# Copying key/value caches from DRAM to DRAM: three copies of 61 to 65 KB pieces become six copies of 4 KB rows

## The chip, the cores and the metric

The kernel runs on one core of one Trainium2 chip. The metric is the device time of one execution in microseconds (us), as the median of three runs. The core's engines are TensorE (PE; PEld is its weight load), VectorE (DVE), ScalarE (ACT), GpSimd (POOL) and SyncE (SP). Transfers run on 16 DMA engines that all of the core's queues share. A transfer that POOL starts goes over the queue that the profile calls q0 (software); one that SP or ACT starts goes over a hardware queue, SP's being q1.

## The reference

One layer of a decoder is computed for a prompt (1024 positions) and for 8 sample sequences of 8 new positions each. Of the many outputs three matter here: the key/value caches of the sample sequences, moved on by 8 rows.

```python
DIL_GROUPS = ((128, 1), (512, 4), (2048, 16))
PAST_LEN = 1024                       # caches hold 128, 512 and 1024 rows
...
for gi, (win, dil) in enumerate(DIL_GROUPS):
    buf = caches[gi][layer]           # (8, 128 | 512 | 1024, 2, 8, 64) float32
    n_prev = buf.shape[1]
    k_all = jnp.concatenate([buf[:, :, 0], k[:, :, gi]], axis=1)
    v_all = jnp.concatenate([buf[:, :, 1], v[:, :, gi]], axis=1)
    ...
    n_all = k_all.shape[1]
    kv_s[gi].append(jnp.stack([k_all[:, n_all - n_prev:], v_all[:, n_all - n_prev:]], axis=2))
```

So the first n_prev - 8 rows of each new cache are rows 8 onwards of the old one, unchanged. One row is 2 x 8 x 64 floats, 4 KB. Of each of the 8 sequences 120, 504 and 1016 rows are copied: 52.5 MB in all. Nothing in the program reads the copies.

## The kernel before

The program is a row of phases, each a block in which every engine has its own instruction stream, in the order in which it is written; streams meet through semaphores. The prompt's attention (`prompt_attn`) is one phase. It goes four times through the loop over `s` (`SP` = 4), each time for two of the eight head slots. Below, "step 0" to "step 3" are these four.

In a step PE multiplies the input with three slices of w_in (`ri` 0, 1, 2: values, keys, queries; 9 tiles each), then works through 32 attention units `u` (16 of kind N, then 16 of kind R). A slice of w_in arrives in `raw` in two halves of four DMAs (`load`, L223), is rounded by ACT (`split_w`, L290), and the remainder is taken by DVE (L360, which counts `w_lo_done`). The first slice of the next step, `load(s + 1, 0)`, is split by ACT and DVE at `u == 8` of this step: ACT comes to that instruction in its stream and waits there, although the units behind it need nothing of it. PE takes its next probabilities from ACT (L309).

SP's stream in a step: the second and third slices of this step; the store of the values (L240) and rows of the value caches (`keep_rows`, L231 to the prompt's caches, L233 to the last 8 rows of the samples' caches); the load of `vP` (L243); the same rows of the keys, six DMAs; then `load(s + 1, 0)`, eight DMAs; three stores of the new positions (L252); and the exchange of the softmax statistics over DRAM (L263 to L269), whose last load DVE awaits in `combine(s)` (L403), which stands in the next step or, for step 3, at the phase's end. The rows of the keys that `keep_rows` writes go out in pieces of 512 bytes: for the three groups 1, 4 and 8 tiles of 128 rows, and 64 rows of the samples each.

POOL's stream in a step: wait until all weights of the step are split (`w_lo_done` at 6s + 6), issue the three cache copies for sequences 2s and 2s + 1 (L277), wait for `at_done` (ACT has the step's result in `attS`, which happens some tiles into the next step), and store `attS` to `s_att` (L282). ACT waits for that store (`att_out`) before it splits the second slice of the next step. The wait for the copies themselves (`cache_moved`) stands at the program's very end (L2196).

Of the kernel before, what the change touches and what calls it, by code (L numbers as in the profile page):

```python
# [20 lines left out]
DB, DS = 8, 8  # L21
# [4 lines left out]
SLOTS, HD, NG = 8, 64, 3  # L26
AW = SLOTS * HD
ATT_W = NG * AW
SP = SLOTS // 2
GROUPS = ((128, 1), (512, 4), (2048, 16))  # L30
PREV = (128, 512, 1024)
# [85 lines left out]
def prompt_attn(nc, io, k):  # L117
# [38 lines left out]
    with ExitStack() as c:  # L156
# [115 lines left out]
        @block.gpsimd  # L272
        def _(pool):
            for s in range(SP):
                pool.wait_ge(w_lo_done, s * 6 + 6)
                for g, name in enumerate(("cache_kv_w128", "cache_kv_w512", "cache_kv_w2048")):
                    pool.dma_start(  # L277
                        io[f"o_kv{g}_sample"][0, :, :PREV[g] - DS].rearrange("(s b) (x r) w s2 e -> s b x (r w s2 e)", b=DB // SP, x=8)[s],
                        io[name][0, :, DS:].rearrange("(s b) (x r) w s2 e -> s b x (r w s2 e)", b=DB // SP, x=8)[s]
                    ).then_inc(k["cache_moved"], 16)  # L280
                pool.wait_ge(at_done, 2 * (s + 1))
                pool.dma_start(io["s_att"][s][:, :SEQ], attS[:]).then_inc(att_out, 16)  # L282
            pool.wait_ge(att_out, 16 * SP)
# [1854 lines left out]
def program(nc, io, phases=99):  # L2138

    def scratch(name, shape):  # L2140
        io[name] = nc.dram_tensor(name, shape, F32).ap()

    scratch("s_qkv", (3, NG, DB, DS, AW))
    scratch("s_att", (SP, P, T))
    scratch("s_v", (SP, SEQ, 2 * P))
    scratch("s_stat", (SP, 2, SEQ, 4))
    scratch("s_gate", (2, KD, P, T))
    scratch("s_merged", (KD, P, T))
    scratch("s_h", (T, D))
    scratch("s_g", (TB // GB, P, KEYS, GB))  # L2150
    scratch("s_f", (TA, D))
    with ExitStack() as c:
        k = {"ident": c.enter_context(nc.sbuf_tensor("ident", [P, P], F32)),
             "cache_moved": c.enter_context(nc.semaphore("cache_moved"))}
        done = 0

        def phase(f, *more):
            nonlocal done
            done += 1
            if done <= phases:  # L2160
                f(nc, io, k, *more)

        mixer_sems = nc.snapshot_sems()
        with ExitStack() as mixer:
            for n in ("xTh", "xTl"):
                k[n] = mixer.enter_context(nc.sbuf_tensor(n, [P, KD, T], F32R))
            phase(load_x)
            phase(prompt_attn)
            phase(sample_attn)
            with ExitStack() as conv:  # L2170
                for n in ("cvh", "cvl"):
                    k[n] = conv.enter_context(nc.sbuf_tensor(n, [P, KD, T], F32R))
                phase(conv_gates)
                phase(branches)
        with ExitStack() as peer:
            for n in ("hBh", "hBl"):
                k[n] = peer.enter_context(nc.sbuf_tensor(n, [P, KD, TB], F32R))
            k["eid"] = peer.enter_context(nc.sbuf_tensor("eid", [P, GTILES, P], U32))
            k["gsel"] = peer.enter_context(nc.sbuf_tensor("gsel", [P, GTILES, P], F32))
            with ExitStack() as ret:  # L2180
                for n in ("hAh", "hAl"):
                    k[n] = ret.enter_context(nc.sbuf_tensor(n, [P, KD, TA], F32R))
                phase(mix_ln1)

                nc.clear_and_free_semaphores(nc.allocated_since(mixer_sems))
                nc.all_engine_barrier()
                k["sel"] = ret.enter_context(nc.sbuf_tensor("sel", [P, 3, NT, P], F32))
                phase(retrieve)
                phase(build_gates)
            k["acc"] = peer.enter_context(nc.sbuf_tensor("acc", [P, KD, TB], F32))  # L2190
            phase(experts)
            phase(ln2_out)
        with nc.Block() as block:
            @block.scalar
            def _(act):
                act.wait_ge(k["cache_moved"], 16 * NG * SP)  # L2196


_INS = ["x_prompt", "x_sample", "cache_kv_w128", "cache_kv_w512", "cache_kv_w2048", "state_conv", "w_in", "conv_w",
# [65 lines left out]
```

## Time and profile before

| | |
|---|---|
| median of 3 runs | 5336.46 us (5331.34 to 5374.12) |
| the profiled execution | 5365.97 us, span 5364.4 us |
| mean granted TensorE clock | 0.856 |
| busy share: PE, DVE, POOL, ACT | 77%, 62%, 36%, 21% |
| `prompt_attn` | up to about 1187 us of the span |
| mean DMA traffic over the span | 183 GB/s |

The span is the time from the first to the last instruction; 1.6 us of the profiled execution lie around it. Busy shares are means over phases with different limits, so what a change in `prompt_attn` is worth must be read from the first 1190 us. Below, a piece is one contiguous run of bytes that a DMA engine moves at a time, a packet in the profile's words.

### The profile page before, as it was taken

What the parts mean: (1) busy time and instruction counts of PE and PEld (TensorE: products, weight loads), DVE (VectorE), ACT (ScalarE), POOL (GpSimd) and SP (SyncE); (2) the same over time, 40 slices, a digit from 0 to 9 for tenths busy, and PEclk for the clock granted to TensorE, in tenths of its full rate; (3) what the DMA queues carried; (4) which work ended last, traced back from release to release, by engine and by line L of the source; (5) the groups of instructions that cost most, each with busy time, mean ns of one, the idle gap of its engine ahead of it and who ended that gap; (6) DMA issues with size and microseconds to landing.
All of it is one profiled execution on the core that took longest, in us unless ns stands there. A gap on an engine that the chain in (4) does not pass through costs nothing. (4 is left out here: it accounts for less than half of the span.)

```text
span 5364.4 us, 65567 instructions
## 1 busy us (share of the span) xinstructions
PE 4131.1 (77%) x25177; PEld 3807.2 (71%) x25177; DVE 3307.7 (62%) x5958; ACT 1113.8 (21%) x1745; POOL 1956.7 (36%) x1380
## 2 busy tenths in 40 slices
PE   7496785969899988798257578787788778887883
PEld 7385674956599988687245468777778778787783
DVE  3132131312122223469989799888899899998995
ACT  1021211121111111134245311111111112121110
POOL 0000000000000000448589766555565556565543
PEclk8677685959899999988678789999899899998996
DMA  4122131327211133310013699888898889898882
GB/s 135 80 58 98 36 124 40 117 83 201 72 60 56 60 102 130 103 41 24 0 63 129 259 345 340 306 317 325 306 334 329 291 331 341 330 344 312 313 283 106
DMA packets 467739, 982.41 MB, mean 183 GB/s; under 512 B 53245, under 2 KB 267645, under 8 KB 465506
## 3 DMA queue, kind: packets, MB, share of 16 engines
q0 software_dynamic: 161824, 619.54, 30.3%
q1 hardware_dynamic: 304514, 355.11, 20.4%
q10 hardware_dynamic: 1152, 4.46, 0.2%
q8 instruction: 155, 2.54, 0.2%
q14 instruction: 94, 0.77, 0.0%
HBM read 901.43 MB, written 131.28 MB: 193 GB/s over the span
## 5 line engine op out<-in xcount | busy, mean ns | idle before, releaser
L59 PE MATMUL e_ps<-coef_h,v_h 128*128 128x288 f32 x2048 | 663.8, 324 | 432.2 <-DVE acc L1929 386.4
L1877 POOL DMA_INDIRECT u_row<-in_peer_u_dram,eid x512 | 632.4, 1235 | 766.7 <-DVE dots L1938 651.5
L59 PEld LDWEIGHTS e_ps<-coef_h,v_h 128*128 128x128 f32 x2048 | 409.9, 200 | 495.1 <-DVE acc L1929 442.2
L1883 POOL DMA_INDIRECT v_row<-in_peer_v_dram,eid x512 | 634.1, 1239 | 189.6 <-issue 157.3
L1954 DVE SCALAR_TENSOR_TENSOR f_row<-v_row,g_coef,f_row 128x1024 f32<-128x1024 f32 x508 | 654.5, 1288 | 1.7 <-DMA v_row<-in_peer_v_dram,eid 0.8
L59 PE MATMUL e_ps<-hBh,u_h 128*128 128x288 f32 x2048 | 617.7, 302 | 28.8 <-DVE u_l L1901 28.8
L60 PE MATMUL e_ps<-coef_l,v_h 128*128 128x288 f32 x2048 | 633.7, 309 | 3.6 <-issue 3.6
L61 PE MATMUL e_ps<-coef_h,v_l 128*128 128x288 f32 x2048 | 632.9, 309 | 0.3 <-issue 0.3
L1938 DVE CUSTOM_DVE_ANT_0 u_row<-u_row,h_row 128x1024 f32<-128x1024 f32 x512 | 623.9, 1220 | 8.2 <-DMA u_row<-in_peer_u_dram,eid 8.2
L60 PE MATMUL e_ps<-hBl,u_h 128*128 128x288 f32 x2048 | 615.2, 300 | 0.0
L61 PE MATMUL e_ps<-hBh,u_l 128*128 128x288 f32 x2048 | 613.6, 300 | 0.0
L59 PEld LDWEIGHTS e_ps<-hBh,u_h 128*128 128x128 f32 x2048 | 399.7, 195 | 29.2 <-DVE u_l L1901 29.2
L61 PEld LDWEIGHTS e_ps<-coef_h,v_l 128*128 128x128 f32 x2048 | 413.2, 202 | 2.7 <-issue 2.7
L60 PEld LDWEIGHTS e_ps<-coef_l,v_h 128*128 128x128 f32 x2048 | 413.0, 202 | 2.3 <-issue 2.3
L1929 DVE TENSOR_TENSOR acc<-e_ps,acc 128x576 f32<-128x576 f32 x504 | 367.2, 747 | 51.0 <-PE e_ps L61 44.7
L60 PEld LDWEIGHTS e_ps<-hBl,u_h 128*128 128x128 f32 x2048 | 398.0, 194 | 0.0
L61 PEld LDWEIGHTS e_ps<-hBh,u_l 128*128 128x128 f32 x2048 | 396.0, 193 | 0.0
L282 POOL DMA_DIRECT2D s_att<-attS x4 | 2.3, 581 | 981.0 <-ACT attS L328 981.0
L59 PE MATMUL c_ps<-xTh,c_wh 128*128 128x384 f32 (+1 forms) x960 | 317.3, 331 | 18.9 <-DVE c_wl L913 18.9
L60 PE MATMUL c_ps<-xTl,c_wh 128*128 128x384 f32 (+1 forms) x960 | 316.7, 330 | 0.0
L61 PE MATMUL c_ps<-xTh,c_wl 128*128 128x384 f32 (+1 forms) x960 | 316.6, 330 | 0.0
L494 PE MATMUL a_ps<-ident,S 128*128 128x128 f32 x312 | 98.3, 437 | 248.6 <-ACT S L309 248.6
(286 smaller groups left out, 8798.4 us busy)
## 6 DMA issues: line engine op xcount, KB each, us to landing
u_raw<-in_peer_uT_dram SPq DMA_DIRECT2D x128, 512.0 KB
v_raw<-in_peer_v_dram SPq DMA_DIRECT2D x128, 512.0 KB
s_g<-gate_block SPq DMA_DIRECT2D x9, 4096.0 KB, 11.2
x_gate<-s_g SPq DMA_DIRECT2D x64, 576.0 KB
out_o_kv_sample_dram<-in_cache_kv_w_dram POOLq DMA_DIRECT2D x4, 8128.0 KB, 159.6
cache<-in_cache_kv_w_dram SPq DMA_DIRECT2D x80, 256.0 KB
c_raw<-in_w_in_dram SPq DMA_DIRECT2D x40, 512.0 KB
w_raw<-in_w_in_dram SPq DMA_DIRECT2D x96, 192.0 KB, 3.7
```

The source lines that it names most:

```text
L59: pe.matmul(out, lh, rh, start=first, stop=False)
L60: pe.matmul(out, lh, rl, start=False, stop=False)
L61: return pe.matmul(out, ll, rh, start=False, stop=last)
L282: pool.dma_start(io["s_att"][s][:, :SEQ], attS[:]).then_inc(att_out, 16)
L494: m = pe.transpose(ps[:, 5 + u % 2, x * P:(x + 1) * P], S[:, u % SR, x * P:(x + 1) * P], k["ident"][:])
L1877: pool.indirect_dma_start(urow[:, r % RING], None, io["peer_u"][0], bass.IndirectOffsetOnAxis(ap=eid[:, r:r + 1], axis=0)).then_inc(urow_i ...
L1883: pool.indirect_dma_start(vrow[:, r % RING], None, io["peer_v"][0], bass.IndirectOffsetOnAxis(ap=eid[:, r:r + 1], axis=0)).then_inc(vrow_i ...
L1929: dve.tensor_tensor(out, new, out, ALU.add).then_inc(o_added, 1)
L1938: dve.tensor_tensor_reduce(urow[:, r % RING], urow[:, r % RING], hrow[:, t % 2], 1.0, 0.0, ALU.mult, ALU.add, dots[:, s % 2, x:x + 1]).the ...
L1954: dve.scalar_tensor_tensor(out=f, in0=vrow[:, r % RING], scalar=coef[:, s % 2, x:x + 1], in1=f, op0=ALU.mult, op1=ALU.add).then_inc(weighe ...
```

## The change

The same bytes go from the same caches to the same outputs, issued by the same engine at the same place. Before, one DMA covered both sequences of a step: an outer dimension of 2, then a run of 480 KB to 4064 KB per sequence, which the build cuts into pieces of 61,440, 64,512 and 65,024 bytes (8, 32 and 64 per sequence). Now each sequence has its own DMA, with an outer dimension r of 15, 63 or 127, a middle one x of 8 whose steps lie 15, 63 or 127 rows apart, and an inner run of one row of 4096 bytes. The wait at the end counts 24 copies for 12.

```diff
@@ -274,10 +274,10 @@
             for s in range(SP):
                 pool.wait_ge(w_lo_done, s * 6 + 6)
                 for g, name in enumerate(("cache_kv_w128", "cache_kv_w512", "cache_kv_w2048")):
-                    pool.dma_start(
-                        io[f"o_kv{g}_sample"][0, :, :PREV[g] - DS].rearrange("(s b) (x r) w s2 e -> s b x (r w s2 e)", b=DB // SP, x=8)[s],
-                        io[name][0, :, DS:].rearrange("(s b) (x r) w s2 e -> s b x (r w s2 e)", b=DB // SP, x=8)[s]
-                    ).then_inc(k["cache_moved"], 16)
+                    for b in range(s * DB // SP, (s + 1) * DB // SP):
+                        pool.dma_start(io[f"o_kv{g}_sample"][0, b, :PREV[g] - DS].rearrange("(x r) w s2 e -> r x (w s2 e)", x=8),
+                                       io[name][0, b, DS:].rearrange("(x r) w s2 e -> r x (w s2 e)", x=8)
+                                       ).then_inc(k["cache_moved"], 16)
                 pool.wait_ge(at_done, 2 * (s + 1))
                 pool.dma_start(io["s_att"][s][:, :SEQ], attS[:]).then_inc(att_out, 16)
@@ -2193,7 +2193,7 @@
             @block.scalar
             def _(act):
-                act.wait_ge(k["cache_moved"], 16 * NG * SP)
+                act.wait_ge(k["cache_moved"], 16 * NG * DB)
```

On POOL's queue at the phase's start, before (numbers behind a name are partitions or outer rows x further dimensions, the last in 4-byte elements):

```order
L272 UNCONDITIONAL_BRANCH
L277 DMA out_o_kv_sample_dram<-in_cache_kv_w_dram 2x8x15360
L277 DMA out_o_kv_sample_dram<-in_cache_kv_w_dram 2x32x16128
L277 DMA out_o_kv_sample_dram<-in_cache_kv_w_dram 2x64x16256
L282 DMA s_att<-attS 128x1024
```

And the same stretch of POOL's queue now:

```order
L272 UNCONDITIONAL_BRANCH
L278 DMA out_o_kv_sample_dram<-in_cache_kv_w_dram 15x8x1024 x2
L278 DMA out_o_kv_sample_dram<-in_cache_kv_w_dram 63x8x1024 x2
L278 DMA out_o_kv_sample_dram<-in_cache_kv_w_dram 127x8x1024 x2
L282 DMA s_att<-attS 128x1024
```

Six issues stand where three stood, ahead of the same store; this repeats in all four steps. No other engine's queue differs.

## Rows read from the trace of the kernel before

**Rows 1.** The profile page: span, and its list of DMA issues.

```profile
span 5364.4 us, 65567 instructions
...
out_o_kv_sample_dram<-in_cache_kv_w_dram POOLq DMA_DIRECT2D x4, 8128.0 KB, 159.6
```

**Rows 2.** Waits in all engines, 0 to 1190 us, longest first in total.

```profile
engine line waited for: us in total, times, longest us
...
ACT w_parts L290 <- DMA w_raw<-in_w_in_dram: 274.7, 14, 83.4
...
PE a_ps L494 <- ACT S L309: 248.6, 7, 84.0
```

**Rows 3.** ACT's longest waits, in 480 to 600 us and in 780 to 880 us.

```profile
ACT w_parts L290 <- DMA w_raw<-in_w_in_dram: 82.0, 2, 80.9
...
ACT w_parts L290 <- DMA w_raw<-in_w_in_dram: 81.7, 2, 80.6
```

**Rows 4.** Timeline of ACT and of PE around the wait of step 0.

```profile
184.90 0.38 ACT L317 ACTIVATE PTs<-a_ps 128x256 f32<-128x256 f32 x1 [1.64 <-PE a_ps L494]
268.64 1.48 ACT L290 ACTIVATE w_parts<-w_raw 128x1536 fp32r<-128x1536 f32 x1 [83.36 <-DMA w_raw<-in_w_in_dram]
271.28 1.48 ACT L290 ACTIVATE w_parts<-w_raw 128x1536 fp32r<-128x1536 f32 x1 [1.16 <-DMA w_raw<-in_w_in_dram]
...
273.31 0.69 PE L494 MATMUL a_ps<-ident,S 128*128 128x128 f32 x2 [84.04 <-ACT S L309]
```

**Rows 5.** Timeline of SP's queue, step 0: start, us, line.

```profile
126.35 0.35 SPq L231 DMA_DIRECT2D out_o_kv_prompt_dram<-kR  x1
...
129.05 132.45 SPq L233 DMA_DIRECT2D out_o_kv_sample_dram<-kR  x1
261.55 5.86 SPq L223 DMA_DIRECT2D w_raw<-in_w_in_dram  x8
```

**Rows 6.** Timeline of POOL, steps 0 to 3.

```profile
102.73 2.21 POOL L277 DMA_DIRECT2D out_o_kv_sample_dram<-in_cache_kv_w_dram  x3 [102.03 <-DVE w_parts L360]
370.85 0.58 POOL L282 DMA_DIRECT2D s_att<-attS  x1 [265.90 <-ACT attS L328]
400.81 2.02 POOL L277 DMA_DIRECT2D out_o_kv_sample_dram<-in_cache_kv_w_dram  x3 [29.38 <-DVE w_parts L360]
...
998.93 2.02 POOL L277 DMA_DIRECT2D out_o_kv_sample_dram<-in_cache_kv_w_dram  x3 [29.38 <-DVE w_parts L360]
1181.92 0.58 POOL L282 DMA_DIRECT2D s_att<-attS  x1 [180.97 <-ACT attS L328]
```

**Rows 7.** Stretches: us, busy time (instructions) by engine, granted clock, DMA share, GB/s.

```profile
104.00:122.00 18.00, 18.00 (x109) 17.46 (x108) 6.65 (x17) 2.21 (x8) 0.95 (x2) 1.00 0.41 157
...
190.00:260.00 70.00, 0.00 (x0) 0.00 (x0) 0.00 (x0) 0.00 (x0) 0.00 (x0) 0.50 0.13 54
280.00:338.00 58.00, 58.00 (x211) 46.99 (x210) 13.34 (x52) 18.37 (x52) 0.00 (x0) 0.50 0.03 1
1080.00:1150.00 70.00, 70.00 (x251) 55.80 (x251) 16.39 (x65) 22.73 (x67) 0.00 (x0) 0.50 0.13 56
```

**Rows 8.** DMA queues in 200 to 260 us: packets, MB, share of 16 engines.

```profile
q0 software_dynamic: 50, 3.25, 12.5%
q1 hardware_dynamic: 50, 0.02, 0.1%
```

**Rows 9.** DMA queues in 102 to 264 us.

```profile
q0 software_dynamic: 1711, 13.44, 19.9%
```

**Rows 10.** DMA queues in 262 to 272 us (pieces of 512 B).

```profile
q1 hardware_dynamic: 4025, 1.97, 68.4%
```

**Rows 11.** DMA queues in 1170 to 1186 us, the store of s_att in pieces of 4 KB.

```profile
q0 software_dynamic: 144, 0.52, 8.0%
```

**Rows 12.** All traffic in 3000 to 3200 us, the expert phase.

```profile
DMA packets 22688, 68.07 MB, mean 340 GB/s; under 512 B 1950, under 2 KB 7710, under 8 KB 22550
```

**Rows 13.** Step 3: SP's timeline, then DVE's.

```profile
1025.33 131.50 SPq L233 DMA_DIRECT2D out_o_kv_sample_dram<-kR  x1
...
1164.26 0.71 SPq L267 DMA_DIRECT2D s_stat<-stat  x1
1168.30 0.37 SPq L269 DMA_DIRECT2D stat_other<-s_stat  x1
...
1153.80 0.23 DVE L397 COPY O_kept<-a_ps 128x64 f32<-128x64 f32 x1 [1.48 <-PE a_ps L507]
1170.67 0.19 DVE L403 TENSOR_TENSOR lead<-stat,stat_other 128x32 f32<-128x32 f32 x1 [16.64 <-DMA stat_other<-s_stat]
```

**Rows 14.** ACT's waits in 340 to 402 us, step 1.

```profile
ACT w_parts_k L290 <- DMA s_att<-attS: 3.2, 1, 3.2
```

## The prediction

> **What bounds the kernel now.** The copies are never waited for until the program's end, so I read first what else waits. In the list of waits of the first 1190 us [rows 2] the largest wait of a computing engine is ACT's for `w_raw`, 274.7 us in 14 times, the longest 83.4; PE's wait for ACT (L309), 248.6 us, is its shadow. The reader is to see in the timelines [rows 4] that ACT is done with unit work at 185.3, stands at L290 until 268.6, and that PE stops with it for 84.0 us. The other two such waits are 80.9 and 80.6 us [rows 3]. PE does nothing at all from 190 to 260 us [rows 7].
>
> Why is `w_raw` late? SP's timeline [rows 5]: the last of the six stores of `kR` takes 132.45 us to issue, and the eight loads of `w_raw` behind it only 5.86 us. The copies were issued at 102.73 [rows 6] and the largest lands about 159.6 us later [rows 1], at 262 to 263: SP is let go just when the copies end. The queues of 200 to 260 us say what happens between [rows 8]: 50 pieces of the copies and 50 of SP's, one for one. 12.5% of 16 engines is two engines; 0.125 x 16 x 60 us / 50 = 2.40 us for each 65,024-byte piece, 27 GB/s per engine. A 512-byte piece needs 0.684 x 16 x 10 us / 4025 = 0.027 us [rows 10], but where it shares an engine with a copy it waits 2.4 us for its turn. In 132 us only about 55 pieces get through, and SP had put 104 to 120 on such an engine (13 tiles x 128 / 16 = 104, and the samples' rows).
>
> How are the copies spread? At 104 to 122 us the DMA share is 0.41, at 190 to 260 it is 0.13 [rows 7]: six and a half engines, then two. So each copy, whose outer dimension is 2, runs on two engines, and the three run on different pairs. Queue q0 shows 1711 packets for 208 pieces of data [rows 9]; the 1503 others are tiny: (8 + 32 + 64) x 14 idle engines = 1456, plus 3 x 16 signals, is 1504. So an engine with no share of a copy still gets a filler for each piece.
>
> **The change part by part.** Removed: the 61 to 65 KB pieces. Added: 4 KB pieces, 2 x (120 + 504 + 1016) = 3280 per step. The store of `s_att` prices one: 0.080 x 16 x 16 us = 20.5 us for 128 of them and 16 tiny ones [rows 11], 0.160 us; at the rate of the large pieces it would be 0.151. I take 0.160, a measured 4 KB piece.
>
> What SP meets on a shared engine is then 0.160 + 0.027 = 0.187 us per piece of its own, for 2.43. From 126.35 us [rows 5] the first half of `w_raw` has to follow 116 to 128 pieces of `kR` with 96 of its own (4 DMAs x 384 / 16): 212 to 224 x 0.187 = 40 to 42 us, so about 168. The second half, 96 more, arrives by 184 to 186. ACT asks for them at 185.3 and 186.8 [rows 4]. Both are in time, by 17 and by 1 to 3 us, even if the engine is busy with a copy all along. Should a 4 KB piece from DRAM to DRAM cost 0.2 us, the second half is 6 to 9 us late; at 0.151 it is 4 us early. I take 1 us late in each of three steps, as ACT must in any case split both halves one after the other.
>
> Saved, then: 83.4 + 80.9 + 80.6 = 244.9 us, less 3. PE's units behind the wait already run at half clock in step 0 (0.50 in 280 to 338 us), and also in step 3, where nothing stalled (0.50 in 1080 to 1150) [rows 7]: both are the 1.2 GHz level, so the clock gives nothing back and takes nothing.
>
> Step 3 has no next weights, but SP is held there too, 131.5 us [rows 13]. It comes late to the exchange of statistics, and DVE waits 16.6 us for it at L403, at the phase's end, with PE behind. The last store and load took 1164.26 to 1170.67, 6.4 us; the last unit's statistics are ready some 7 us before DVE's last copy at 1153.8, so an SP that is free has the exchange done when DVE asks: 16.6 us saved. I keep 0 as the other bound.
>
> The three extra issues per step lie on POOL, which waits from 105 to 371 us anyway [rows 6]: about 0.7 us each, nothing on the path. Behind them stands only the store of `s_att`. ACT waits for that 3.2 us [rows 14], and this becomes the place to watch: if the copies are still in q0 when it is issued, ACT, the next weights and POOL's next copies wait. In a step without the stall the store comes 183 us after the copies (1181.92 - 998.93, step 3) [rows 6].
>
> So all depends on how many engines each copy gets. If 127 rows spread over 16 engines, an engine gets 8 + 8 + 32 + 32 + 64 + 64 = 208 pieces: 33 us at full rate. Copies read and write DRAM; the most the expert phase moves is 340 GB/s on average [rows 12], and if the two directions share that, 13.1 MB need 77 us. Even then SP's pieces get their turns one for one and the copies end at 180, before ACT asks. The sum against the profiled execution is 5366.0 - 244.9 + 3 - 16.6 = 5107.5. That execution lies 29.5 us above the median of the three; against the median the same 258.5 us give 5078. I forecast this.
>
> **A rule of the skill that bears on it.** The rows hold two shapes on q0. An outer dimension of 2 got two engines, and another two for the next copy [rows 7]. One of 128, the store of `s_att`, was there in 3.2 us [rows 14], where one engine would need 20.5 us for its pieces: it was spread. Between them 127 is open: a number of engines that must divide it is 1, a spread with shares of unequal size gives 16. The Trainium skill ("DMA: Bandwidth & Descriptors", section "Why a DMA increments its semaphore by 16 and not by 1") says a DMA runs on the largest number up to 16 that divides the slowest dimension, on consecutive engines that go round for POOL's DMAs; by that rule, the trace agrees for 2. By it 15 rows get 15 engines, 63 get 9 and 127, a prime, just one. The same section names an exception, that some direct copies from POOL get 16 engines with the rows shared out rounded up, and 127 rows are its example; no row here has such a DMA. The sum is 5078 by the exception and one of the rivals (a) and (b) by the rule.
>
> **The rivals.** (a) The number of engines must divide 127, so each 127-row copy has one, the two sequences' side by side. Each such engine has 1016 pieces, 163 us, with up to 128 of the smaller copies, 20 us, and SP's pieces between, some 9 us: over at 102.7 + 170 to 190. For it: the pairs in rows 7. Against it: the spread store of 128. The stall still goes, but step 0 would now end near 256, so the copies overlap the exchange and the next step's first loads (192 pieces x 0.187 = 36 us for 5.2). I put 8 to 12 us per step on that and no gain in step 3's exchange: 5336.5 - 242 + 30 = about 5125 (5100 to 5170).
>
> (b) The slower one: one engine per 127-row copy, and one after the other. Every copy puts a piece or a filler for each of its 1016 pieces into all 16 engines' queues (the fillers of rows 9), ten times what all three copies of a step put there before (104). If a queue does not hold two such copies, POOL can't write the second until the first is drained. They then take 2 x 163 us, and the store of `s_att` lands 330 us after the copies' issue. From there to the next copies are 30 us (370.85 to 400.81) [rows 6], so a step takes 363 us for 299 ((998.93 - 102.73) / 3): 3 x 64 = 192 us; and step 3 ends 147 to 150 us later. That is 5336 + 341 = 5680 (5620 to 5740). It decides from the point where the copies outlast the 183 us. Against it: no row shows such a limit. The skill gives a size ("SBUF — State Buffer", section "SBUF size: 192, 224, or 256?"): 16 KiB per partition for descriptors, of 16 bytes each by its DMA page; read as one partition per engine this would be 1024, room for one copy of 1016 and not for two, an estimate. No run here shows it.
>
> (c) Nothing changes: an engine gives the copies' queue not one 4 KB piece but some sixteen per turn, so SP still waits 2.4 us for each of its own, and one engine per copy keeps that up for 160 us. The skill's page on DMA (section "Queues, rings and completion order") speaks of 9 to 17 descriptors per turn; the one-for-one of rows 8 speaks against it, though with large pieces. With 16 engines even this costs nothing, since the copies are over at 180 at the latest. Time 5336.
>
> **How the numbers follow.** The forecast 0.48 (own range 5055 to 5110: the three runs lie 43 us apart, and the 16.6 may stay); (a) 0.14; (b) 0.28; (c) 0.05; 0.05 for cases between. Between sixteen engines and one the rows decide little, one shape on each side, and 127 is nearer to 128 than to 2: 0.53 to 0.47, with (c) and the cases between taken from both. Of one engine I hold (b) twice as likely as (a), for 1016 pieces are ten times what the trace shows a queue to hold. Faster by over 1%, which is about what three runs that spread by 0.8% can tell from no change: 0.63; slower by over 1%: 0.32; within: 0.05. Leaving out no more than 2 in 10 needs most of (b): 5055 to 5710.
>
> **What would show it.** In the changed profile: ACT's wait for `w_raw` at `u == 8` under 5 us in steps 0 to 2 (the stall's term); SP's sixth `kR` store under 15 us to issue (the turn's term); the DMA share just after the copies' issue near 0.9 for some 35 to 75 us (sixteen engines), or 0.13 and 0.06 for 160 us and more (one engine); DVE's wait at L403 gone; `s_att` still about 3 us. I am wrong if POOL or ACT waits long at the store of `s_att`, with copies 160 us apart in q0: then it is (b), and steps grow to some 360 us.

## The result, and the profile after

| | before | changed |
|---|---|---|
| median, 4 runs each | 5345.06 us (5331.34 to 5374.12) | 5812.54 us (5793.39 to 5848.73) |
| ratio | | 1.0875 (95% interval 1.0803 to 1.0947) |
| span of the profiled execution | 5364.4 us | 5791.8 us |
| mean granted clock | 0.856 | 0.841 |

The change makes the kernel 467 us slower. I had forecast 5078. The loss lies in the prompt's attention: POOL's first instruction of the next phase starts at 1653.93 us, for 1186.63 before, 467 us later. That this is the difference of the medians too is chance. The spans of these two executions differ by 427 us only, because the phases behind, in which nothing was changed, took 4138 us for 4178; in the traces of the other variants they take from 4144 to 4189 us.

POOL's timeline answers to [rows 6] (start, us, engine, line, operation, count, idle time before and what ended it):

```profile
102.20 3.14 POOL L278 DMA_DIRECT2D out_o_kv_sample_dram<-in_cache_kv_w_dram  x4 [101.49 <-DVE w_parts L360]
128.19 6.68 POOL L278 DMA_DIRECT2D out_o_kv_sample_dram<-in_cache_kv_w_dram  x1 [22.86 <-issue]
300.57 6.67 POOL L278 DMA_DIRECT2D out_o_kv_sample_dram<-in_cache_kv_w_dram  x1 [165.70 <-issue]
467.59 0.59 POOL L282 DMA_DIRECT2D s_att<-attS  x1 [160.35 <-issue]
495.54 2.97 POOL L278 DMA_DIRECT2D out_o_kv_sample_dram<-in_cache_kv_w_dram  x4 [27.36 <-DVE w_parts L360]
...
1650.43 0.59 POOL L282 DMA_DIRECT2D s_att<-attS  x1 [160.10 <-issue]
1653.93 0.90 POOL L638 MEMSET QB<- 128x960 f32 x1 [2.91 <-POOLq L156]
```

The four small copies go out at once; then POOL stands 22.9 us, issues the first 127-row copy, stands 165.7 us, issues the second, stands 160.4 us, and only then stores `attS`. Nothing that the trace shows releases it ("issue"). From the first copy to the store it is 365 us, for the 183 us in which nobody would have waited. The rest of a step follows: 28 us from the store to the next copies. A step takes 393 to 396 us for 299. This was the prediction's sign for rival (b).

Who waits, in 0 to 1700 us (engine, line, for whom, us in total, times, longest), beside [rows 2] and [rows 14]:

```profile
POOL out_o_kv_sample_dram L278 <- issue: 758.0, 8, 169.4
POOL s_att L282 <- issue: 640.9, 4, 160.4
ACT w_parts_k L290 <- DMA s_att<-attS: 548.8, 3, 190.4
DVE w_parts_k L360 <- ACT w_parts_k L290: 541.0, 3, 187.8
...
PE a_ps L59 <- DVE w_parts_k L360: 528.3, 3, 183.6
...
PE b_ps L746 <- DMA new<-s_qkv: 228.8, 1, 228.8
```

It reads as a chain: POOL's store is late, so ACT may not split the second slice of weights, so DVE has no remainder, so PE stands in the middle of the next step's products. The last row belongs to the end of step 3: the next phase starts only when POOL is through with this one, and PE has nothing to do until that phase's first loads arrive.

The stretches, as in [rows 7], say how many engines work:

```profile
104.00:120.00 16.00, 16.00 (x97) 15.82 (x96) 5.33 (x13) 1.72 (x7) 1.34 (x2) 1.00 0.89 295
...
310.00:460.00 150.00, 0.00 (x0) 0.00 (x0) 0.00 (x0) 0.00 (x0) 0.00 (x0) 0.50 0.11 27
```

The 15- and 63-row copies fill nearly all engines (0.89, 295 GB/s). A 127-row copy moves 27 GB/s, what one engine moves. The share of 0.11 is more than 1/16 because of the fillers; queue q0 in the same 150 us has, beside [rows 9],

```profile
DMA packets 13920, 4.01 MB, mean 27 GB/s; under 512 B 12954, under 2 KB 12954, under 8 KB 13920
...
q0 software_dynamic: 13920, 4.01, 11.4%
```

966 rows of 4 KB and 12,954 tiny packets: the tail of 15 x 1016 fillers. In this stretch a row takes 150 us / 966 = 0.155 us; the forecast had 0.160. From the start of its issue to its landing this copy takes 166.7 us, 0.164 us a row, because the first 6.7 us are POOL's issuing.

And the stall that I had expected to go is gone. SP's queue, beside [rows 5]:

```profile
128.58 0.60 SPq L233 DMA_DIRECT2D out_o_kv_sample_dram<-kR  x1
129.23 4.35 SPq L223 DMA_DIRECT2D w_raw<-in_w_in_dram  x8
```

0.60 us for 132.45. But these two lines say little of the price of a turn. POOL stood until 128.19 us and was issuing the large copy until 134.87, and in 128 to 134 us the copies' queue q0 moves nothing:

```profile
DMA packets 3280, 1.63 MB, mean 271 GB/s; under 512 B 103, under 2 KB 3280, under 8 KB 3280
...
q1 hardware_dynamic: 3280, 1.63, 95.8%
```

So SP met a copy here only with the tail of its loads. Where a copy was under way, its small transfers did suffer. The four of a step that exchange the statistics have 1040 packets each, 65 on every engine. They land after 14.2 to 16.1 us in the changed kernel, for 2.2 to 4.5 without any copies, and DVE waits for the last of them (L403) 7 to 12 us in steps 0 to 2 and 26.9 in step 3, where the kernel before has 16.6 in all.

### The profile page after: what moved, and what is told of

Read it like the earlier page. It is cut to its first block and busy times, and to the rows that moved or that the text cites. A ratio compares the mean times of both kernels' runs of the same rounds, so it can differ in the third digit from the quotient of the medians.

```text
span 5791.8 us, 65579 instructions
## 1 busy us (share of the span) xinstructions
PE 4077.2 (70%) x25177; PEld 3761.7 (65%) x25177; DVE 3307.3 (57%) x5958; ACT 1113.5 (19%) x1745; POOL 2010.2 (35%) x1392
## 5 line engine op out<-in xcount | busy, mean ns | idle before, releaser
L59 PE MATMUL a_ps<-w_parts_k,xTh 128*128 128x384 f32 (+1 forms) x288 | 101.8, 353 | 528.3 <-DVE w_parts_k L360 528.3
L59 PEld LDWEIGHTS a_ps<-w_parts_k,xTh 128*128 128x128 f32 (+1 forms) x288 | 53.9, 187 | 530.5 <-DVE w_parts_k L360 529.4
L278 POOL DMA_DIRECT2D out_o_kv_sample_dram<-in_cache_kv_w_dram x24 | 65.4, 2730 | 941.6 <-issue 758.0
L360 DVE TENSOR_TENSOR w_parts_k<-w_raw,w_parts_k 128x1536 fp32r<-128x1536 f32 x8 | 13.7, 1753 | 541.0 <-ACT w_parts_k L290 541.0
```

Source lines behind the costliest of these rows:

```text
L59: pe.matmul(out, lh, rh, start=first, stop=False)
L278: pool.dma_start(io[f"o_kv{g}_sample"][0, b, :PREV[g] - DS].rearrange("(x r) w s2 e -> r x (w s2 e)", x=8), io[name][0, b, DS:].rearrange( ...
L360: dve.tensor_tensor(lo, raw[:, f], hi.bitcast(F32), ALU.subtract).then_inc(w_lo_done, 1)
```

## The experiments

All are variants of the changed kernel (the last one has no copies at all), each timed against the kernel before in runs on the same chip. Theory A: the number of DMA engines that a copy gets must divide its outer dimension, so 127 gets one; and POOL can't have two such copies under way.

### Exchanging the two dimensions

```diff
-... .rearrange("(x r) w s2 e -> r x (w s2 e)", x=8)
+... .rearrange("(x r) w s2 e -> x r (w s2 e)", x=8)
```

> The changed kernel with the middle and the outer dimension of every copy exchanged (x outermost, then r). A run of r rows is contiguous again, so the build merges them: 16 pieces of 30 KB, 32 of 64,512 B and 64 of 65,024 B per sequence, outer dimension 16, 32, 64. Theory A (the number of engines decides: a prime outer dimension of 127 puts 4 MB on one engine): 16 engines per copy, the 13.1 MB of a step are over within about 45 us at the 295 GB/s seen in 104 to 120 us of the changed kernel, before ACT asks for w_raw at 82 us; the stall of 245 us and the 16.6 us of step 3 go: 5345 - 262 = 5083 us (5055 to 5110). Theory B (large pieces starve SP's queue however they are spread): SP still waits 2.4 us per piece of its own, the stall stays: 5345. Theory C (issuing six copies for three, one per sequence, is what costs): about 5810 as the changed kernel.

Measured: 5094.32 us, ratio 0.9512 (0.9477 to 0.9546). Theory A holds, B and C fall: the pieces are as large as before, and one DMA per sequence is issued as in the changed kernel. SP was still held, but only while the copies lasted:

```profile
127.87 13.74 SPq L233 DMA_DIRECT2D out_o_kv_sample_dram<-kR  x1
141.66 6.87 SPq L223 DMA_DIRECT2D w_raw<-in_w_in_dram  x8
```

```profile
104.00:120.00 16.00, 16.00 (x97) 15.62 (x97) 6.08 (x16) 2.21 (x8) 0.47 (x1) 1.00 1.04 355
...
150.00:185.00 35.00, 33.67 (x150) 25.89 (x148) 12.31 (x45) 10.57 (x38) 0.00 (x0) 0.74 0.08 22
```

All 16 engines at once, and by 150 us the copies are over.

### Other outer dimensions, 4 KB rows throughout

Only the shape of the largest copy differs: 127 x 8 becomes 8 x 127, 2 x 508, 126 x 8 or 16 x 63. The last two leave 8 rows over, which go as a small copy of their own. In the 16 x 63 variant the 63 x 8 copy becomes 14 x 36 as well.

```diff
-... .rearrange("(x r) w s2 e -> r x (w s2 e)", x=8)
+... .rearrange("(x r) w s2 e -> r x (w s2 e)", x=(8, 8, 127)[g])      # eight
+... .rearrange("(x r) w s2 e -> r x (w s2 e)", x=(8, 8, 508)[g])      # two
+... [:8 * 126].rearrange("(x r) w s2 e -> r x (w s2 e)", x=8)         # 126
+... [:1008].rearrange("(x r) w s2 e -> r x (w s2 e)", r=16)           # sixteen; 504 rows: r=14
```

> The changed kernel with the two sizes exchanged in the largest copy alone: outer dimension 8, middle one 127 rows (8 rows apart), inner one 4 KB. Same pieces of 4 KB, same number of copies, same order; the 15- and 63-row copies stay. Theory A: 8 engines per large copy, 127 pieces x 0.163 = 21 us each instead of 165 us, copies over by 60 us after the issue; no wait at s_att, no stall at w_raw: 5083 us (5055 to 5110). Theory B' (4 KB pieces far apart are slow in DRAM, or their 1016 descriptors are slow to write): 5810 us as the changed kernel.

> The changed kernel with an outer dimension of 126 for 127 in the largest copy (126 x 8 rows), and the 8 rows that are left as a small copy of their own. Nearly the same pieces, bytes and distances as the changed kernel. Theory A (the number of engines is the largest up to 16 that divides the outer dimension: 14 for 126, 1 for 127): 72 pieces per engine, 12 us; copies over by about 50 us after the issue, 5083 us (5050 to 5110). Theory A-less (an outer dimension above 16 that is not a multiple of 16 goes to one engine, or 4 KB pieces far apart are slow): 5810 us.

> Rows of 4 KB spread as widely as the shapes allow: outer dimension 16 (63 rows, 16 apart), with the last 8 rows as a small copy of their own, 14 (36 rows) and 15 (8 rows). Against e2_eight_by_127 only the number of engines of the large copy differs, 16 for 8. Theory A: the copies are over by about 45 us after the first issue for 60; nothing waited for them in e2_eight_by_127, so the same time, 5083 us (5050 to 5110).

> The changed kernel with the largest copy as outer dimension 2, middle one 508 rows (2 rows apart), inner one 4 KB: two engines per large copy as in the kernel before, but pieces of 4 KB for 65 KB. The 15- and 63-row copies stay. This tries the first term of the forecast, that SP waits 0.16 us for 2.4 us at its turn. Theory A: 508 x 0.163 = 83 us per copy; two copies of 509 entries side by side if the queue takes both (copies over by 110 to 125 us after the first issue), one after the other if not, as in e3_halves (by about 190 us). The stall at w_raw is under 3 us in either case: 5083 us, up to 5130 us if s_att is a little late. Theory B (a copy that holds few engines for long starves SP whatever its piece): the stall stays, 5300 us or more.

| outer x middle | engines by the divisor rule | packets of q0, step 0 | us | ratio |
|---|---|---|---|---|
| 127 x 8 (the change) | 1 | 34,656 | 5812.54 | 1.0875 (1.0803 to 1.0947) |
| 126 x 8 | 14 | 4512 | 5077.98 | 0.9491 (0.9447 to 0.9534) |
| 16 x 63 | 16 | 3584 | 5079.24 | 0.9490 (0.9439 to 0.9541) |
| 8 x 127 | 8 | 6208 | 5081.33 | 0.9473 (0.9442 to 0.9503) |
| 2 x 508 | 2 | 18,400 | 5144.76 | 0.9560 (0.9505 to 0.9615) |

The packets of q0, from the first copy of step 0 to just before its `s_att` store, count the engines. With fillers, each copy puts on all 16 engines as many packets as its busiest engine has pieces, and one more at the end. For 126 x 8 the divisor rule gives (8 + 1) + (56 + 1) + (72 + 1) + (1 + 1) = 141 for one sequence, times 2 x 16 = 4512, exactly what the trace has; were the 126 rows on all 16 engines, at most 8 rows each, it would be 4256. The other four rows come out exactly too, and with them 9 engines for 63.

126 for 127 in an otherwise like copy is worth some 735 us. Slow rows, slow descriptors and "anything that isn't a multiple of 16" are out; what remains is the divisor.

The variant with two engines is the test of the turn's price, for here SP does meet the copies. In 130 to 180 us:

```profile
q1 hardware_dynamic: 4417, 2.17, 15.2%
q0 software_dynamic: 825, 2.29, 11.6%
```

2.29 MB are about 560 rows, 280 on each of the two engines; SP's 4417 packets are 276 on each engine. It is one for one again, now at 50 us / 280 = 0.18 us a turn for a forecast 0.187. The stall is gone: SP's sixth store takes 7.67 us and the eight loads 33.12, and ACT waits 3.5, 4.4 and 0.3 us for the second half of `w_raw` in steps 0 to 2, where it waited 81 to 83. The forecast had 1 us each, the expectation under 3.

The time is above the expected 5083 and its bound of 5130 by 15 us, though the ratio's interval reaches 5102 against a 5367.63 of before. Its trace shows where: steps 0 to 2 take 221, 225 and 218 us from copies to copies, where 8 x 127 takes 218, 213 and 217, and step 3 takes 190 to its store for 167. The difference in step 3 is the exchange of the statistics, first in 8 x 127, then in 2 x 508:

```profile
906.94 0.19 DVE L404 TENSOR_TENSOR lead<-stat,stat_other 128x32 f32<-128x32 f32 x1 [1.41 <-DMA stat_other<-s_stat]
944.50 0.19 DVE L404 TENSOR_TENSOR lead<-stat,stat_other 128x32 f32<-128x32 f32 x1 [22.86 <-DMA stat_other<-s_stat]
```

Each of its transfers needs 65 turns on an engine that a copy holds, 10 us or more by the price above (an estimate).

### How many copies the queue holds

```diff
+for xs in (slice(0, 4), slice(4, 8)):                 # halves of the largest copy only; quarters: 4 x 2
+    pool.dma_start(dst[:, xs], src[:, xs]).then_inc(k["cache_moved"], 16)
...
+nc = _bacc.Bacc(..., dynamic_dma_scratch_size=15872)  # the small queue alone
...
+for g, name in reversed(tuple(enumerate(...))):       # large first alone
```

> The changed kernel with each 127 x 8 copy cut into two of 127 x 4, so four copies of 508 pieces per step for two of 1016; outer dimension still 127, everything else as in the changed kernel. Theory A1 (one engine per copy; copies stand one after the other because the queue holds about 1024 entries per engine and each copy takes one entry per piece in every engine's queue): two halves fit at a time and run side by side on two engines, two rounds of 83 us, the store of s_att lands about 205 us after the first issue, a step takes about 233 us: 5345 - 3 x 66 + 20 = 5167 us (5140 to 5220). Theory A2 (copies from POOL on one engine run one after the other whatever their size, for instance all on the same engine): four times 83 us, no change against the changed kernel: 5810 us.

> e3_halves with the memory for descriptors cut from 16384 to 15872 bytes of a partition, 992 entries of 16 bytes for 1024; nothing else differs. Theory A1: two halves need 2 x 509 = 1018 entries, which no longer fit, so the four halves run one after the other, 4 x 83 us: 5800 us. Theory A2, and any theory in which the size of the queue plays no part: the same time as e3_halves.

Halves: 5501.45 us, ratio 1.0277 (1.0240 to 1.0313); with 992 entries instead of 1024: 5816.28 us, ratio 1.0846 (1.0808 to 1.0885). Nothing but 512 bytes of descriptor memory differs, and 315 us. That the queue's size decides is shown; A2 falls. POOL's timelines of the first step, first with 1024 entries:

```profile
102.53 7.70 POOL L281 DMA_DIRECT2D out_o_kv_sample_dram<-in_cache_kv_w_dram  x5 [101.83 <-DVE w_parts L361]
206.52 9.08 POOL L281 DMA_DIRECT2D out_o_kv_sample_dram<-in_cache_kv_w_dram  x2 [96.29 <-issue]
302.95 4.54 POOL L281 DMA_DIRECT2D out_o_kv_sample_dram<-in_cache_kv_w_dram  x1 [87.35 <-issue]
```

then with 992:

```profile
103.02 7.70 POOL L281 DMA_DIRECT2D out_o_kv_sample_dram<-in_cache_kv_w_dram  x5 [102.32 <-DVE w_parts L361]
206.38 4.55 POOL L281 DMA_DIRECT2D out_o_kv_sample_dram<-in_cache_kv_w_dram  x1 [95.66 <-issue]
294.70 4.54 POOL L281 DMA_DIRECT2D out_o_kv_sample_dram<-in_cache_kv_w_dram  x1 [83.76 <-issue]
380.73 4.54 POOL L281 DMA_DIRECT2D out_o_kv_sample_dram<-in_cache_kv_w_dram  x1 [81.50 <-issue]
```

Two halves (2 x 509 entries) go together in the first and never in the second. But the first took three rounds where I expected two, 5501 for 5167: the second half did not follow when the small copies were done.

> e3_halves with the order of the copies turned round: the four halves of the 127-row copies first, then the 63-row, then the 15-row copies. In e3_halves the first half ran alone, then two side by side, then one: three rounds where I had expected two. Theory A1' (at its first issue the queue still held the small copies, and POOL frees room only in the order of issue): with an empty queue two halves of 509 entries go side by side at once, two rounds of about 90 us, store of s_att at about 205 to 215 us, a step 235 to 245 us: 5190 us (5150 to 5240). Theory A1'' (two halves never go in together from a fresh start, for another reason): three rounds or more as in e3_halves, 5500 us.

5234.27 us, ratio 0.9759 (0.9713 to 0.9804), within the range given for A1': from an empty queue two go at once.

```profile
101.84 9.31 POOL L281 DMA_DIRECT2D out_o_kv_sample_dram<-in_cache_kv_w_dram  x2 [101.13 <-DVE w_parts L361]
203.70 9.07 POOL L281 DMA_DIRECT2D out_o_kv_sample_dram<-in_cache_kv_w_dram  x2 [92.55 <-issue]
299.81 2.94 POOL L281 DMA_DIRECT2D out_o_kv_sample_dram<-in_cache_kv_w_dram  x4 [87.04 <-issue]
```

Two accounts were left: POOL waits for the oldest copies only, or for all that it has issued.

> The changed kernel with each 127 x 8 copy cut into four of 127 x 2 (254 pieces), small copies first. What it tells apart is how POOL goes on when the next copy does not fit into the queue. Small copies take 132 entries, a quarter 255: three quarters fit behind them (897 of 1024), the fourth does not. Theory W (POOL waits until everything it has issued is done): the fourth quarter is issued when the first three are done, about 50 to 60 us after the first copy; then four at once, then the last one. Theory F (POOL waits only for the oldest copies that give it the room): the fourth is issued once the small copies are done, about 20 to 25 us after the first copy, as POOL did in the changed kernel. The time is the same by both, 5083 us (5050 to 5130): the copies are over before 183 us either way.

5099.37 us, ratio 0.9501 (0.9463 to 0.9538). The timeline decides for W: three quarters go with the small copies, and the fourth only 67 us after the first copy (W had 50 to 60, F 20 to 25), with three more:

```profile
101.59 13.95 POOL L281 DMA_DIRECT2D out_o_kv_sample_dram<-in_cache_kv_w_dram  x7 [100.88 <-DVE w_parts L361]
168.67 14.38 POOL L281 DMA_DIRECT2D out_o_kv_sample_dram<-in_cache_kv_w_dram  x4 [53.13 <-issue]
226.54 3.61 POOL L281 DMA_DIRECT2D out_o_kv_sample_dram<-in_cache_kv_w_dram  x1 [43.49 <-issue]
```

The same rule gives the rounds of all four variants. It also gives what the changed kernel's timeline left open, why POOL stood 160 us before its little store. The large copy has 1016 + 1 entries and the store 8 + 1 (144 packets on 16 engines [rows 11]), together 1026. Behind a half, 509 + 9, the store went out at once. In the quarters 4 x 255 = 1020 entries did go together, so the limit lies from 1020 to 1025. Two entries less in the copy should thus have let the store go right behind it and freed ACT 160 us earlier. This was not tried, and the copies themselves would have taken POOL as long.

### Taking the store out of POOL's hands

```diff
-                pool.wait_ge(at_done, 2 * (s + 1))
-                pool.dma_start(io["s_att"][s][:, :SEQ], attS[:]).then_inc(att_out, 16)
...
+                act.wait_ge(at_done, 2 * (s + 1))          # in ACT's turned_out
+                act.dma_start(io["s_att"][s][:, :SEQ], attS[:]).then_inc(att_out, 16)
```

> The changed kernel with the store of attS to s_att issued by ACT on its own hardware queue, behind its own wait for at_done, and no longer by POOL behind the copies. The copies stay as they are. Theory A (what costs is that the store, and ACT behind it, stand behind the copies in POOL's stream and queue): ACT's waits at L290 for s_att (548.8 us in the changed kernel) fall to about 3 us each, the steps go back to about 216 us, and PE has done with the prompt's attention by about 900 us. The copies still take 365 us per step in POOL's queue, 102 + 3 x 365 + 205 = about 1400 us until POOL has issued the last, and POOL stands at the end of the phase: 1400 for 1187 us of before, so 5345 + 215 = 5560 us (5500 to 5620). Theory D (the single busy engine slows SP's and everybody's transfers, and this costs): no gain against the changed kernel, 5810 us.

5782.13 us, ratio 1.0781 (1.0740 to 1.0822): outside what A gave, and hardly better than the changed kernel. The trace says that neither theory had it. ACT's waits for `s_att` did vanish, 548.8 us to 7.1, so the chain read above was right. PE has done with step 3 at 1050.5 us, for a forecast 900: with an engine always busy, ACT's waits for the first slices (L288, `w_parts`) grew to 136.1 us, for 25.9 in the kernel without copies, which is D's part. And then all engines stand until 1614:

```profile
1447.45 6.67 POOL L278 DMA_DIRECT2D out_o_kv_sample_dram<-in_cache_kv_w_dram  x1 [160.07 <-issue]
1614.32 0.90 POOL L638 MEMSET QB<- 128x960 f32 x1 [160.20 <-POOLq L156]
```

POOL leaves the phase (L156) only when its last copy is done. I had counted to its issue. Eight copies of 167 to 190 us from issue to issue and four times some 25 for the small ones fill 102 to 1614 us whoever stores `attS`: the copies in POOL's queue are themselves the path. The wait at the phase's end shows in other variants too: 82.8 us with the halves, 22.0 with the large copies first.

### No copies at all

The loop over the copies and the last wait are taken out, so the older rows of the samples' caches are not written.

> The kernel without the cache copies: they, and the wait for them at the end, are left out, so the sample caches' older rows are not written. It says what a step costs when nothing of the copies is in the way, the floor for any way of spreading them. Theory A (spread copies are hidden but for SP's short waits): within 1% of e1_per_sequence, e2_eight_by_127 and e8_sixteen_small, 5080 us (5050 to 5110). If the spread copies still cost by traffic: 5000 us or less.

5073.06 us, ratio 0.9457 (0.9427 to 0.9488). The variants with eight engines or more are within 0.6% of it. Spread copies are all but free, and a still better shape would have little left to win; 126 x 8, 16 x 63 and 8 x 127 beat both kernels and can't be told apart.

## Why the prediction was wrong, by its steps

**What bounds the kernel now: right.** One piece of SP's for one of the copies', 2.4 us a turn, 83 us of stall in three steps. Without copies at all the kernel is 288 us faster (5361.12 to 5073.06), with 8 x 127 283; the forecast had 258.5. In the profiled 8 x 127 execution the prompt's attention ends 264 us earlier.

**The price of a turn with 4 KB pieces: right, but one user of it was left out.** A row takes 0.155 us for 0.160, and in 2 x 508 a turn 0.18 for 0.187, with 0.3 to 4.4 us left of each stall. That the changed kernel has no stall at `w_raw` is in part luck: SP's transfers went out while POOL stood or was issuing. The exchange of the statistics also pays per turn, and the prediction put nothing on that: its transfers land after 14.2 to 16.1 us in the changed kernel, for 2.2 to 4.5 without copies. One sum is wrong, without effect: at 0.2 us a row the second half of `w_raw` would be 9 to 12 us late and not 6 to 9. And 13.1 MB a step (52.5 MB in all) are thousands of KB; queue q0 moved 13.44 MB.

**The number of engines: this step failed.** "Between sixteen engines and one the rows decide little ... and 127 is nearer to 128 than to 2." The rows could not decide, and I let a likeness of sizes do it. Factors count, not sizes: 126, 16, 8 and 2 are spread, 127 is not. The Trainium skill's rule ("DMA: Bandwidth & Descriptors", "Why a DMA increments its semaphore by 16 and not by 1"), the largest number up to 16 that divides the slowest dimension, gives all five rows of the table, to the packet. The exception that it names, with 127 rows as its example, did not apply to these copies from DRAM to DRAM. With one engine per copy and no room in the queue for two, POOL needed 365 us from the first copy of a step to its store, for 183; the sum had all copies over within about 77. The rows even held a hint: three copies with an outer dimension of 2 on three different pairs [rows 7], which fits the rule, whose engines go round from one copy to the next.

**Rival (b): the right mechanism, mis-sized.** I gave it 5680 (to 5740); it is 5812. The step was put at 363 us, measured 393 to 396, the last one 147 to 150 longer, measured 179. What was left out: POOL waits 23 us for the small copies before the first large one, since it waits for all that is issued; each large copy costs 6.7 us of POOL's issue time, during which nothing of the next moves; and SP's pieces stretch the first of the pair to 172 us. The limit of 1024 entries, which I had worked out from the Trainium skill ("SBUF — State Buffer", section "SBUF size: 192, 224, or 256?"), is borne out by the runs with 1024 and 992 entries, and by 1020 going together and 1026 not.

**Rivals (a) and (c)** did not happen. The one-for-one turns of 2 x 508 speak against (c). The 8 to 12 us per step that (a) gave one engine busy beside the next step's loads was too little: in the variant with ACT's store ACT waited 136 us at `w_parts` in all for 25.9 without copies.

**The 16.6 us of step 3: right for spread copies only.** In 8 x 127 the wait was 1.4 us. In 2 x 508 it was 22.9 and in the changed kernel 26.9.

## What to carry to other kernels

Before reshaping a DRAM-to-DRAM copy from POOL, factor its outermost dimension: in every shape tried here the largest divisor up to 16 was the number of engines, and 127, a prime, was one engine at 27 GB/s. Count the pieces of the busiest engine too: they and one more are the entries that the copy takes in every engine's queue, and when a transfer from POOL does not fit, POOL stands until all its copies are done, with whatever is written behind them. A few busy engines also slow every small transfer of the other queues that is cut into many tiny pieces. A large background copy is cheapest short and wide: with all 16 engines even 65 KB pieces cost nothing here, since they were over before anybody needed the engines.

## What the runs showed of the hardware beyond that

POOL's issue time grows with the entries: 6.67 us for 1017, 4.54 for 509, 3.6 for 255, 0.74 on average for 9 and 57. But entries are not all: the 509 of a 2 x 508 copy took 2.66. And the granted clock moved where nothing was changed for it: in the exchanged-dimensions variant the units of step 3 ran at 1.00, which is the 2.4 GHz level, where [rows 7] and the steps before had 0.50:

```profile
610.00:680.00 70.00, 70.00 (x242) 53.68 (x240) 20.01 (x72) 25.65 (x74) 0.00 (x0) 0.50 0.02 1
800.00:860.00 60.00, 58.67 (x359) 47.51 (x358) 26.24 (x102) 28.32 (x93) 0.00 (x0) 1.00 0.04 6
```

From copies to store that step took 131 us, and 129 in the 16 x 63 variant, where the clock stayed up too. It took 167 in 8 x 127, where PE was just as busy before and the clock fell:

```profile
752.00:800.00 48.00, 48.00 (x289) 46.74 (x287) 17.13 (x43) 4.98 (x18) 4.47 (x5) 1.00 0.91 298
...
850.00:900.00 50.00, 50.00 (x178) 40.10 (x178) 11.95 (x45) 15.11 (x44) 0.00 (x0) 0.50 0.01 1
```

What held it up was not tried. It may be part of why the runs of one variant scatter by 1%.
